# Hybrid encoder layer: token sums of block 0 from the transposed x, loads of x a block ahead, a reordered fourth block

### Which function is being tuned?

```python
h = rms_norm(x, pre_g)                                  # x: (32, 2048, 1024) float32
u, v, g_a, z, g_b = split(h @ W_in, 5 parts of 512)
a = gelu(u) * (W_s . layer_norm(gelu(v)) + b_s) * silu(g_a)   # W_s: 4 heads of 128x128, per chunk of 128 tokens
f = Re(fft over tokens and over 128 channels of a group)(z)   # 4 groups
b = (f @ w_f + b_f) * silu(g_b)
y = concat[a, b] @ W_out
out = x + rms_norm(y, post_g)
```

### Which lines change?

Block 0 of the first batch takes its token sums from xT: ScalarE squares the four chunks of xT into scratch, TensorE sums over partitions by 32 float32 matmuls with a column of ones (step sq0), and ScalarE copies the sums out. x of block 0 is not loaded at the start. Half of the casts of the first weight part (u) go from VectorE to ScalarE. The loads of x have a step of their own (xl), the first pair of a block and xT a block ahead, the second pair at the start of the block before; the squares (x) move behind the v groups. In the start-up, gb and ga come first, then half of the WZ groups, the squares and h of block 1, the other WZ groups, fold and z. In the fourth block, z stands behind two gb groups, h of the next block before z, each tile follows with a group of gb or ga behind it, and the mix B stands before the last ga group and the gates. The last chunk of output is finished and stored in two halves, by two queues.

```diff
-    yield from four("x", 0)
     yield ("xt", 0)
     yield ("win", 0)
+    yield ("sq0", 0)
     yield ("rb", 0)
     yield from four("h", 0)
...
     yield ("win", 3)
+    yield ("wz_ld", 0)
+    yield ("xt", 1)
+    yield from four("xl", 1)
     yield from four("gb", 0)
-    yield ("wz_ld", 0)
+    yield from four("ga", 0)
+    yield ("const_ld", 0)
+    for k in range(4):
+        yield ("WZ", k)
     yield from four("x", 1)
-    yield ("xt", 1)
-    yield ("const_ld", 0)
-    yield from four("ga", 0)
-    for k in range(8):
+    yield ("rb", 1)
+    yield from four("h", 1)
+    for k in range(4, 8):
         yield ("WZ", k)
     yield ("fold", 0)
     yield from z(0)
-    yield ("rb", 1)
-    yield from four("h", 1)
+    yield ("xt", 2)
+    yield ("xl", 8)
+    yield ("xl", 9)
...
-            at = {5: [("fold", n)]}
+            at = {4: [("fold", n)]}
             if m < N:
-                at[0] = [("xt", m), ("x", 4 * m), ("x", 4 * m + 1)]
-                at[3] = [("x", 4 * m + 2)]
-                at[6] = [("x", 4 * m + 3)]
+                at[0] = [("x", 4 * m), ("x", 4 * m + 1), ("xl", 4 * m + 2), ("xl", 4 * m + 3)]
+                at[5] = [("x", 4 * m + 2), ("x", 4 * m + 3)]
+            loads = [("xt", m + 1), ("xl", 4 * m + 4), ("xl", 4 * m + 5)] if m + 1 < N else []
             if blk < 3:
                 tasks = v + u + gb + z(n) + ga
-                at[11] = [("rb", m)]
+                at[10] = [("rb", m)]
                 for i in range(4):
-                    at[12 + i] = [("h", 4 * m + i)]
+                    at[11 + i] = [("h", 4 * m + i)]
+                at[15] = loads
...
             else:
-                tasks = v + u + z(n) + [("zN", b)]
-                for i in range(4):
-                    tasks += [gb[i]] + tile(b, i)
-                tasks += [ga[0]] + tile(b, 4) + ga[1:4] + [("B", 16 * b + g) for g in range(4)] + gate
+                t = [tile(b, i) for i in range(5)]
+                tasks = v + u + gb[0:2] + z(n) + [("zN", b)]
+                tasks += t[0] + gb[2:3] + t[1] + gb[3:4] + t[2] + ga[0:1] + t[3] + ga[1:2] + t[4] + ga[2:3] + [("B", 16 * b + g) for g in range(4)] + ga[3:4] + gate
                 if m < N:
-                    at[12] = [("rb", m), ("h", 4 * m), ("h", 4 * m + 1)]
-                    at[16] = [("h", 4 * m + 2), ("h", 4 * m + 3)]
-                at[20] = [("xr", 16 * b + p) for p in range(5)]
+                    at[9] = [("rb", m)] + four("h", m)
+                    at[15] = loads
+                at[18] = [("xr", 16 * b + p) for p in range(5)]
...
+                if kind == "xl":
...
+                    d = h.dma_start(out=xs[o % 2][:], in_=x_h[b, i * 128:(i + 1) * 128, :])
+                    if o >= 6:
+                        d._wait_ge(sq_done, o - 1)
+                    else:
+                        d._wait_ge(mm["sq0"], 1)
+                    d.then_inc(ld_x[o % 2], 16)
...
+                elif kind == "sq0":
...
+                    for c in range(4):
+                        for k in range(8):
+                            m = h.matmul(pm[:, c:c + 1], lhsT=sq_f[k // 2][:, 512 * (k % 2) + 128 * c:512 * (k % 2) + 128 * c + 128], rhs=c_one,
+                                         start=k == 0, stop=k == 7)
...
+                elif kind == "sq0":
+                    for i in range(4):
+                        h.activation(out=sq_f[i], in_=xt[i][:].rearrange("p a c -> p (a c)"), func=AF.Square, scale=1.0 / 32.0)._wait_ge(ld_xt[i], 16).then_inc(sq_done, 1)
...
+                elif kind == "h" and o == 0:
...
+                    for k in range(4, 8):
+                        e = h.activation(out=wi[:, k, 0:512], in_=stg[k // 2][:, 512 * (k % 2):512 * (k % 2) + 512], func=AF.Copy, scale=preg[:, k:k + 1])
...
+                    for cs in (slice(0, D),) if o < 16 * NB - 1 else (slice(0, 512), slice(512, D)):
+                        h.scalar_tensor_tensor(out=xr[s][:, cs], in0=ot[o % 2][:, cs], scalar=col(RY, 1, o), in1=xr[s][:, cs], op0=ALU.mult, op1=ALU.add
+                                               ).then_inc(fin_done, 1)
```

More of the change, by code:

```diff
@@ L82, in steps @@
             m = n + 1
-            at = {5: [("fold", n)]}
+            at = {4: [("fold", n)]}
             if m < N:
-                at[0] = [("xt", m), ("x", 4 * m), ("x", 4 * m + 1)]
-                at[3] = [("x", 4 * m + 2)]
-                at[6] = [("x", 4 * m + 3)]
+                at[0] = [("x", 4 * m), ("x", 4 * m + 1), ("xl", 4 * m + 2), ("xl", 4 * m + 3)]
+                at[5] = [("x", 4 * m + 2), ("x", 4 * m + 3)]
+            loads = [("xt", m + 1), ("xl", 4 * m + 4), ("xl", 4 * m + 5)] if m + 1 < N else []
             if blk < 3:
                 tasks = v + u + gb + z(n) + ga
-                at[11] = [("rb", m)]
+                at[10] = [("rb", m)]
                 for i in range(4):
-                    at[12 + i] = [("h", 4 * m + i)]
+                    at[11 + i] = [("h", 4 * m + i)]
+                at[15] = loads
                 if n == 1:
                     tasks += [("const", 0)] + four("gate", 0)
-                    at[9] = [("late", 0)]
+                    at[15] = loads + [("late", 0)]
                 if n == 2:
@@ L133 @@
 XR_PER_BATCH = [len(range(s, 16, N_XR)) for s in range(N_XR)]
-GROUPS = ("R", "rb", "WZ", "zO", "zA", "zB", "zN", "u", "v", "gb", "ga", "gate", "A2", "A0", "AO", "B", "wf")
+GROUPS = ("R", "sq0", "rb", "WZ", "zO", "zA", "zB", "zN", "u", "v", "gb", "ga", "gate", "A2", "A0", "AO", "B", "wf")
 def bank_tables(order, n_banks):
@@ L236, in build_program @@
         ones = E[0][:, 128:256]
-        x_in = [xs[0][:], xs[1][:], vnf[0], vnf[1]]
+        sq_f = [xs[0][:], xs[1][:], vnf[0], vnf[1]]
         xr = [hef[:, 0:1024], hef[:, 1024:2048], hof[:, 0:1024], hof[:, 1024:2048], vnf[0], vnf[1]]
@@ L256, in build_program @@
         sgn = cols[:, 22:24]
+        c_one = cols[:, 24:25]
         def col(base, width, o, at=0):
@@ L267, in build_program @@
             sem("ld_preg"), sem("ld_cols"), sem("ld_bs"), sem("ld_wsT"), sem("ld_wf"), sem("ld_tcs"), sem("ld_dft"), sem("ld_pg"))
-        ld_x = [sem(f"ld_x{i}") for i in range(4)]
+        ld_x = [sem(f"ld_x{i}") for i in range(2)]
         ld_xt = [sem(f"ld_xt{i}") for i in range(4)]
@@ L275, in build_program @@
         st_out = [sem(f"st_out{i}") for i in range(N_XR)]
-        c_set, wsb_done, cst_done, wb_done, wi_done, wz_done, wo_done, tz_done = (
-            sem("c_set"), sem("wsb_done"), sem("cst_done"), sem("wb_done"), sem("wi_done"), sem("wz_done"), sem("wo_done"), sem("tz_done"))
+        st_last = sem("st_last")
+        c_set, wsb_done, cst_done, wb_done, wi_done, wia_done, wz_done, wo_done, tz_done = (
+            sem("c_set"), sem("wsb_done"), sem("cst_done"), sem("wb_done"), sem("wi_done"), sem("wia_done"), sem("wz_done"), sem("wo_done"), sem("tz_done"))
         mm = {k: sem("mm_" + k) for k in GROUPS}
+        ss0_done = sem("ss0_done")
         sq_done, xe_done, xp_done, rh_done, rl_done, h_done, carry_done, fold_done = (
@@ L304, in freed @@
                 return [(sqy_done, 2 * o + half + 1), (yg_done, 2 * o + half + 1)]
-            one = {"R": (cst_done, 4 * o + 4), "rb": (h_done, 4 * o + 4), "WZ": (wz_done, 2 * o + 2), "zO": (zO_done, o + 1), "zA": (zA_done, o + 1), "zB": (zB_done, o + 1), "zN": (zN_done, o + 1),
+            one = {"R": (cst_done, 4 * o + 4), "sq0": (ss0_done, 1), "rb": (h_done, 4 * o + 4), "WZ": (wz_done, 2 * o + 2), "zO": (zO_done, o + 1), "zA": (zA_done, o + 1), "zB": (zB_done, o + 1), "zN": (zN_done, o + 1),
                    "u": (gu_done, o + 1), "v": (gv_done, o + 1), "gb": (sgb_done, o + 1), "ga": (sga_done, o + 1), "gate": (gate_done, o + 1),
@@ L313, in xr_count, with cast_done @@
             return XR_PER_BATCH[p % N_XR] * b + p // N_XR
-        def x_slot(o):
-            return (o, 1) if o < 4 else (o % 2, o // 2)
+        def cast_done(j):
+            return (wia_done, 2 * j - 2) if j in (2, 3) else (wi_done, 2 * j + 2 if j < 2 else 2 * j - 2)
         def by_kind(pz):
@@ L341, in _ @@
             for kind, o in order:
-                if kind == "x":
+                if kind == "xl":
                     b, i = divmod(o, 16)
[L344 to L348, removed]
+                    d = h.dma_start(out=xs[o % 2][:], in_=x_h[b, i * 128:(i + 1) * 128, :])
[4 more added lines that the diff above has]
+                    d.then_inc(ld_x[o % 2], 16)
                 elif kind == "xt":
@@ L361, in _ @@
                         if j_stg >= N_STG:
-                            d._wait_ge(wi_done, 2 * (j_stg - N_STG) + 2)
+                            d._wait_ge(*cast_done(j_stg - N_STG))
                         d.then_inc(ld_stg[s], 16)
@@ L367, in _ @@
                         s = j_stg % N_STG
-                        h.dma_start(out=stg[s], in_=wzT_h[g])._wait_ge(wi_done, 2 * (j_stg - N_STG) + 2).then_inc(ld_stg[s], 16)
```

(60 more changed lines are left out.)

### What did one profiled run look like?

One profiled execution on the slowest core, in us unless ns is written; L12 is line 12 of the kernel. 1 busy time (PEld: TensorE's weight loads), 2 busy tenths in 40 slices (PEclk: granted clock), 3 DMA queues, 4 the chain that ended last, 5 costly groups with the idle time before them and its releaser, 6 DMA issues.

```text
span 930.7 us, 13140 instructions; the slowest of 8 cores (921.2 to 930.7 us)
## 1 busy us (share of the span) xinstructions
PE 826.2 (89%) x4304; PEld 415.7 (45%) x4304; DVE 572.4 (61%) x860; ACT 373.8 (40%) x761; POOL 263.2 (28%) x520
## 2 busy tenths in 40 slices
PE   0596999689997999979999899988999799989994
PEld 0253544354443554444444454554444345554441
DVE  0645566469873545658884555548885455548884
ACT  2141538332344455532333555442332564532331
POOL 0022223203442223312442324221343332311342
PEclk9997999799999899999999899999999899999997
DMA  8977766331796531512687324503489425004385
GB/s 253 309 213 230 202 204 160 135 108 52 246 264 236 181 112 71 182 30 107 207 280 281 137 82 145 164 18 137 125 283 316 140 88 181 1 1 136 119 286 184
DMA packets 45058, 153.71 MB, mean 165 GB/s; under 512 B 5536, under 2 KB 5696, under 8 KB 44864
## 3 DMA queue, kind: packets, MB, share of 16 engines
q1 hardware_dynamic: 35776, 119.31, 42.0%
q0 software_dynamic: 9216, 33.56, 9.1%
HBM read 119.26 MB, written 33.55 MB: 164 GB/s over the span
## 4 chain that ended last, share of the span: by engine, by line
PE 68%; issue 13%; DVE 7%; POOL 5%; ACT 2%; DMA 2%; SPq 1%; ACTq 0%; POOLq 0%; DVEq 0%
PE p_M L434 26%; PE p_M L555 24%; PE p_M L474 7%; PE p_M L432 6%; DVE s_H L707 2%; DMA s_he<-w_in 2%; POOL s_stt L842 2%; PE p_M L538 1%; PE p_M L517 1%; ACT s_xs L574 1%; POOL s_gu L847 1%; PE p_M L449 1%; PE p_M L524 1%; POOL s_stt L831 1%; DVE s_sgb L800 1%
## 5 line engine op out<-in xcount | busy, mean ns | idle before, releaser
L434 PE MATMUL p_M<-s_H,s_wi 128*128 128x512 bf16 x1536 | 353.3, 386 | 28.5 <-DVE s_H L707 23.6
L434 PEld LDWEIGHTS p_M<-s_H,s_wi 128*128 128x128 bf16 x1536 | 150.8, 99 | 219.2 <-DVE s_H L707 25.3
L847 POOL TENSOR_TENSOR s_gu<-s_gu,s_sga 128x512 bf16<-128x512 bf16 x64 | 73.5, 1151 | 250.1 <-ACT s_sga L619 250.1
L652 ACT ACTIVATE s_gv<-p_M 128x512 f32<-128x512 f32 x128 | 75.2, 593 | 165.4 <-PE p_M L555 165.4
L555 PE MATMUL p_M<-s_wo,s_gu 128*128 128x512 bf16 x512 | 121.0, 379 | 5.1 <-DVE s_sgb L800 5.1
L555 PE MATMUL p_M<-s_wo,s_sgb 128*128 128x512 bf16 x512 | 120.9, 379 | 0.0
L432 PE MATMUL p_M<-s_wi,s_H 128*128 128x512 bf16 x512 | 115.7, 385 | 5.9 <-DVE s_H L707 4.8
L707 DVE TENSOR_TENSOR s_H<-s_xt,p_M 128x1024 bf16<-128x1024 f32 x64 | 74.1, 1217 | 73.9 <-PE p_M L449 73.9
L812 DVE TENSOR_TENSOR s_zt<-p_M,s_postg 128x512 f32<-128x512 f32 x128 | 82.4, 685 | 37.7 <-ACT s_gv L652 36.0
L574 ACT ACTIVATE s_xs<-s_xs 128x1024 f32<-128x1024 f32 x62 | 65.3, 1054 | 58.6 <-DMA s_xs<-x 58.1
L750 DVE SCALAR_TENSOR_TENSOR p_M<-p_M,s_cols,s_cst 128x512 f32<-128x512 f32 x64 | 48.0, 751 | 57.9 <-PE p_M L491 57.8
(11 more groups left out here) (86 smaller groups left out, 860.2 us busy)
## 6 DMA issues: line engine op xcount, KB each, us to landing
s_xt<-xT SPq DMA_DIRECT2D x64, 512.0 KB, 6.6
s_xs<-x SPq DMA_DIRECT2D x62, 512.0 KB, 6.8
s_he<-x SPq DMA_DIRECT2D x24, 512.0 KB, 5.5
s_ho<-x SPq DMA_DIRECT2D x24, 512.0 KB, 6.9
out<-s_he POOLq DMA_DIRECT2D x24, 512.0 KB, 5.8
out<-s_ho POOLq DMA_DIRECT2D x24, 512.0 KB, 6.6
s_vn<-x SPq DMA_DIRECT2D x18, 512.0 KB, 6.7
out<-s_vn POOLq DMA_DIRECT2D x16, 512.0 KB, 6.3
```

Of the source, the lines that this page charges most:

```text
L434: m = h.matmul(pm[:].rearrange("p (a c) -> p a c", a=2), lhsT=wi[:, k, c0 + 128 * j:c0 + 128 * (j + 1)], rhs=halves(Hn[:, k, :]), start=k ...
L652: h.activation(out=gv[j % 2][:], in_=pM[bank[kind, o, dh]][:], func=AF.Square, scale=1.0 / 32.0, accum_out=col(SSY, 2, o, dh))._wait_ge(mm ...
L847: h.tensor_tensor(out=gus, in0=gus, in1=sga[o % 2][:], op=ALU.mult)._wait_ge(sga_done, o + 1).then_inc(gm_done, 1)
```

### What were the times without the change?

| | |
|---|---|
| time, median of 3 | 934.69 us (934.19 to 935.21) |
| profiled execution | 932.24 us, span 930.7 us |
| TensorE matmul (PE) | 826.2 us busy, 89% |
| VectorE (DVE) | 572.4 us, 61% |
| ScalarE (ACT) | 373.8 us, 40% |
| GpSimd (POOL) | 263.2 us, 28% |
| DMA | 153.71 MB, mean 165 GB/s |

### What was predicted before the run?

TensorE, busy 89% of the span, was taken to bound the kernel, so only its gaps could be won. Terms -14 -11 -6 -4 +6 -3 -1 = -33 took 934.7 to about 902 us; predicted 903, range 892 to 917.

### What happened to the run time?

Run time went down by 3.3%.

| | before | after |
|---|---|---|
| time, median | 934.95 us (934.19 to 936.73) | 903.43 us (902.06 to 908.31) |
| ratio, 95% interval | | 0.967 [0.963, 0.971] |
| profiled execution, span | 932.24 us, 930.7 us | 902.06 us, 900.5 us |
| TensorE matmul busy | 826.2 us, 89% | 828.2 us, 92% |

The account below looks back on a forecast made before the run.

Parts of the forecast that it names:

- the broadcast of the row factors: Steady part, four batches: 15.1 of its 31.5 us of waits come from late second x loads; minus 14 us.
- the fold: Steady part: transform matmuls wait 19.6 us for it, 7.7 at the start; two gb groups now stand before them; minus 11.
- h: Steady part, fourth block: the wait for h, 23.6 less 16.3 us, goes as h runs under the z matmuls; minus 6.
- the output product: Steady part: the mix moved ahead of the last ga group covers L555's wait of 5.1 us; minus 4.
- new waits: First tile after the Nyquist column, about 1 us a batch, and the earlier broadcast in the fourth block; plus 6 us.
- the start: Start-up: u about 7 us earlier, about 4 given back in block 1; minus 3 us net.
- the steady sum: Terms for the four batches: -14, -11, -6, -4 and +6 us.
- give-back: Start: block 1's second loads wait for squares behind ga, VectorE stops in h behind WZ evictions; about 4 us lost.
- The split last store: End of the kernel: the last store in two halves saves 1 us.
- The rival: Waits only move, to broadcast and first tile; block 1's late loads cost 10 us against 7; about 938 us; chance 0.03.

### Why was the prediction right, and where its steps were not?

The forecast was 903 us and the time is 903.43. The main mechanism was right, but that the number fits so closely is luck, for two errors cancelled: by the traces the steady part won about 37 us where 29 were forecast (14 for the broadcast of the row factors, 11 for the fold, 6 for h, 4 for the output product, less 6 for new waits), and the start lost 6.6 us where 3 were to be won.

- **Main cause, right in place: the loads of x and xT issued a block ahead.** With these loads put back alone, all else as changed, the kernel took 931.92 us against 931.69 for the kernel before on the same chip (ratio 1.0007, 0.999 to 1.0023): nothing of the 3.3% is left. In the traces the first three blocks of the second batch go from 105.1 to 96.3 us, and to 107.4 with the loads put back. The parts don't add, so the 3.3% is not the worth of the loads by themselves: with the loads put back the squares keep their new, later place, which makes these blocks 2.3 us longer than before, and the old order of the fourth block put back alone also loses about two thirds of the gain (920.8 us, ratio 0.9878). Whether the loads of x would have done it without those of xT, no run shows.
- **The reason given for it was wrong in detail.** The prediction said that the broadcast of the row factors waits because the second pair of x loads is issued late. It was the first pair: issued at the end of a batch, when the profile has the DMA engines busy throughout (shares of 0.92 to 1.05), it held up ScalarE for 10.75 us, and with it the v tiles. That is why the win was larger than the 14 us put down: three waits for a v tile went too (3.9 us in all, in no term of the sum), and so did the matmuls at the low clock behind the gaps.
- **The step that failed in the steady sum: only idle time was added up.** A gap also cost the matmuls behind it. In the first three blocks of a batch the same work kept TensorE busy 99.13 us at a granted clock of 0.97 before and 96.30 us at 1.00 after. These 2.8 us a batch stood in no term. So the first three blocks won 8.8 us a batch, 26 us in the three batches after the first, where the term for the broadcast had 14.
- **Fold and h moved under other matmuls: right, and the fold under-sized.** The prediction took 7.7 us of TensorE's 19.6 us of waits for the fold to be in the start; that longest wait was in the fourth block of the first batch (181.16 us), so 16.2 us were there to be won, not 12, and all went. With the fourth block put back to its old order alone the kernel took 920.8 us (ratio 0.9878 to the kernel before), and the fourth block of the second batch 53.9 instead of 49.3 us (52.1 before the change).
- **The mix by w_f moved forward: wrong.** It was to cover the waits of the output product for the gated tiles, a win of 4 us. These 5.1 us went, but the mix itself now waits 2.95 us in each batch for VectorE's last tile, with eight matmuls at half speed behind: 11.8 us of waits. VectorE needs about 3.6 us a tile there (0.43 and 0.41 us for E, four of about 0.7 for T) and TensorE's work from one tile to the next is shorter, about 3.1 us. With the mix put back behind the last ga group the trace has 201.7 us from one output product to the next instead of 203.6; the time of the slowest core was not settled.
- **The start: wrong in sign.** The first u was to come 7 us earlier, since 2 MB less are loaded ahead of it; it came 1.1 us later (34.77 against 33.67; 33.50 to 34.77 in the six traces with the sums, 32.37 and 33.67 in the two without). The missing term is the float32 sums, which stood at nothing, as the chain that ended last in the changed kernel shows (start us, us, what):

```profile
14.34 1.06 ACT s_vn L602
...
15.44 11.27 PE p_M L460 x52
...
28.98 1.02 PE p_M L475 x8
...
34.77 9.16 PE p_M L449 x32
...
66.67 2.08 ACT s_xs L598 x4
...
68.77 4.75 DMA s_xs<-x
...
76.73 1.02 PE p_M L475 x8
```

  In this chain of the changed kernel the squares end at 15.4 us, the sums take 11.27 us more, and rb and h follow. Behind ga the second pair of block 1's loads (4.75 us), the broadcast at 76.73 us and half of the WZ groups (float32 products that prepare the weights of z) come one after another. That give-back was forecast (4 us) and is 5.5: from first u to first v of block 1 it was 51.2 us, and is 56.8. The first v before and after the change:

```profile
84.91 9.68 PE L432 MATMUL p_M<-s_wi,s_H 128*128 128x512 bf16 x32 [4.78 <-DVE s_H L707]
```

```profile
91.54 8.05 PE L447 MATMUL p_M<-s_wi,s_H 128*128 128x512 bf16 x32
```

  With the sums kept and the order from gb on as before, the first v of block 1 came at 84.72 instead of 91.54 us and the kernel took 897.79 us (ratio 0.9645 to the kernel before); with the whole old start it took 897.4 us (0.9633). Their intervals overlap that of the change, so the size of the loss rests on the traces. So the order, not the sums, lost most of the start; the sums only failed to win it.
- **New waits were forecast as 6 us; there are more.** The first tile of the transform along the tokens, behind the Nyquist column: 3.8 us, as said. Mix: 11.8 us. And one that was not thought of, 5.6 us once, ahead of the last v tile of the first batch's fourth block: the last load of w_out now stands behind six loads of 512 KB made ahead in the issuing queue, it lands 13.2 us after its issue at 161.10 us, ScalarE waits for it ahead of the third block's last ga tile, and that tile's bank comes free late. With the loads put back this wait is not in the trace. So in the first batch the 7.7 us of waiting for the fold went and this wait came. ScalarE's instructions there:

```profile
174.31 1.06 ACT L658 ACTIVATE s_wo<-s_T 128x1024 bf16<-128x1024 f32 x1 [11.06 <-DMA s_T<-w_out]
175.27 0.58 ACT L656 ACTIVATE s_sga<-p_M 128x512 bf16<-128x512 f32 x1
```

- **The split last store: forecast -1 us, measured 0.** From the end of the last output product to the end of the span it is 13.6 us in both traces. No run took this part alone.
- **The rival did not come about.** It had the waits only move, to the broadcast and the first tile, while block 1's late loads cost the start more than it wins: about 938 us. In the steady part the waits went; but the 3.8 us of the first tile, the wait that moved to the mix and the lost start are of its kind.

### What carries over to other kernels?

A wait that the profile puts on GpSimd or TensorE can begin in an in-order queue of another engine: follow it back to the first engine that sits idle for a DMA, and issue that load before the DMA engines fill up with the stores of the stage that ends. Count with a gap on TensorE also the matmuls behind it that may run at the lower clock: here 2.8 us a batch in the first three blocks. When a load or a step moves forward in a shared list, look at what now stands behind it in the same queue: here that cost 5.6 us once for a weight load behind six others, 1.9 us a batch for the mix, and the start.

### What did the runs show of the hardware that was not expected?

- **A gap of 2.46 or 2.95 us on TensorE was followed by matmuls at about half speed.** After a wait of 2.95 us the changed kernel's window from 420 to 424.4 us has a granted clock of 0.64, and eight 128x512 matmuls took 3.47 us in place of 1.91; in the kernel before the window from 414.4 to 418.2 us has 0.55, behind 2.46 us:

```profile
414.48 3.56 PE L434 MATMUL p_M<-s_H,s_wi 128*128 128x512 bf16 x8 [2.46 <-DVE s_H L707]
```

  The levels are 1.2 and 2.4 GHz; 0.55 and 0.64 are means over windows with both. With waits of 1.20 and 1.28 us (in the kernel with the mix behind the last ga group) the matmuls behind took their usual time (1.04 us for four, 1.90 for eight). Not every longer wait did it: behind the 2.83 us for the fold in the kernel before the next matmuls all took their usual time (1.08 us for eight), while with the fourth block in its old order and the loads a block ahead, after the same 2.83 us, the third eight took 1.96 us in place of 1.07. The Trainium skill (TensorE: Matmul & The Clock Gate, "What's actually happening") has a clock gate that sets the clock by how busy TensorE has been; the traces here agree, with a clock of 1.00 over the 96.3 us without a gap and of 0.55 and 0.64 behind gaps.
- **Small float32 matmuls cost their weight loads.** The 32 sums over 128 partitions with one column each are 64 matmul instructions in the trace, and the chain has 11.27 us for 52 of them, 0.22 us each. Two of its groups by line (busy us, mean ns, then idle us before), and the windows of the sums and of the second half of the WZ groups in the changed kernel (length, busy us of matmul and of weight load, VectorE, ScalarE, GpSimd, then clock, DMA share, GB/s):

```profile
L460 PE MATMUL p_M<-s_cols,s_vn 128*128 128x1 f32 x32 | 7.6, 353 | 0.9 <-ACT s_vn L602 0.9
L460 PEld LDWEIGHTS p_M<-s_cols,s_xs 128*128 128x128 f32 x32 | 7.3, 330 | 11.6 <-ACT s_xs L602 11.6
```

```profile
15.44:26.70 11.26, 11.25 (x52) 11.17 (x52) 1.76 (x4) 0.00 (x0) 0.00 (x0) 1.00 1.01 324
...
76.70:80.00 3.30, 3.27 (x20) 3.30 (x21) 2.15 (x2) 0.00 (x0) 0.00 (x0) 0.52 0.74 280
```

  Weight loads were under way in 11.17 of the 11.26 us. A float32 weight load of 128x128 took 330 ns on the mean here and 192 ns in the WZ groups of the kernel before, a bf16 one of the same shape 98 to 99 ns. The granted clock reads 1.00 in that stretch, though the spacing of the matmuls (0.22 us) is twice that of the WZ groups (0.11 us). That reading can't be taken at its word: from 34 to 38 us it is 1.00 too, while TensorE got through only eight 128x512 matmuls in 3.23 us of work, where eight take 1.91 later. Where the clock reads 0.52, from 76.7 us on, the WZ matmuls with 128 columns are 0.22 to 0.24 us apart, as far as the sums with one. This points to the low clock for half of the 11.27 us; no run settles it. The Trainium skill (TensorE: Matmul & The Clock Gate, "Weight-path perf modes — Fast Weight Load (FWL) and DoubleRow") says that the fast weight load is turned on only for types other than float32; the 192 against 98 ns fit that, but don't show that it is the cause.
- **The DMA engines, not the issue, made x late:** with shares of 0.92 to 1.05 between 264 and 288 us, a row block issued at 273.37 us was usable at 290.62 us, 17.2 us later; the median over the kernel was 6.8 us.
